# A hybrid attention, state-space and conv-FFN layer: all of the second modulation ahead of the query latents, and the state model's chunk kernels one block ahead

## Chip, cores and metric

One program runs on the 8 cores of one Trainium2 chip. Every core holds 64 of the 512 latent tokens, computes what it needs of the other tokens itself, and reads the same weights. The metric is the device time in microseconds of the slowest core. "DVE" is VectorE, "ACT" ScalarE, "POOL" GpSimd, "PE" TensorE, "SP" the queue that issues nearly all DMAs.

## What is computed

The reference, cut to what matters here (`x` 512 x 1024, `ctx` 256 x 1024, float32):

```python
mod = silu(c) @ w_mod + b_mod                 # 6 rows of 1024: shifts, scales, gates
h   = rmsnorm(x)*(1+sc1)+sh1                  # the same for ctx, with c_ctx
cq, ckv, kr, u, gl = split(h @ w_in)          # query latents, kv latents, rotary key, SSM input, gates
a = attention(q(cq), k(ckv, kr), v(ckv)) @ w_o_attn
s = glu(gelu(y(u)))                           # y: two scans over 768 tokens, 32 groups x 64 complex states
x = x + g1 * ((sigmoid(ga)*a + sigmoid(gs)*s) @ w_out)
x = x + g2 * conv_ffn(rmsnorm(x)*(1+sc2)+sh2) # up 1024->5632, 3-tap conv, silu gate, down 2816->1024
```

The scans are done in chunks of 8 tokens (96 chunks, in an order of its own for each core and direction). In a chunk the result is a product with a kernel of 15 x 16 taps (`Kf`, spread into `TTm`); between chunks a complex state is carried: chunk inputs times `BP` (`Win` once turned), rotated by a table `E`, scanned with a real decay, rotated back, and multiplied by `CP`. The 32 groups go in 4 blocks of 8, two groups to a partition set.

## The kernel before

Weights come as 84 panels of up to 1 MB, in the order of the list `STREAM`, loaded by SP one after the other into a ring of 6 slots of 8 KB per partition (5 once the query latents are in, 3 from the fifth gate panel on, since tables and attention tiles then lie where slots 3 to 5 were). `positions()` gives each panel its slot, and `load(n)` (L500 to L506) waits until the panel that was there is used. From panel 43 (`N_LATE`, the first `glu` panel) on, panels also go into `LATE` slots, each with the semaphore that frees its memory.

In order of time a core does this:

- **Modulation 1** on PE (`mod1_products`), the norm and the turning of x and ctx; then the kv latents (L1658), the SSM input `u`, the query latents `cq`, keys and values `ukv`, the queries `uq`, and 8 gate panels. Gates 5 to 7 stand between the turnings of the keys of two heads each (L1729).
- **Modulation 2** (`mod2_panel`, L1183): 16 panels, each two DVE instructions of 128 x 1024 that multiply a panel with `c_row` and accumulate. 11 panels are taken ahead of `cq`; panel 11 after the query statistics, 12 and 13 after the keys are ready, 14 while the keys are turned, 15 in two halves in the first heads of the attention.
- **DVE** between them: block 1's table `BP` (12 instructions, after panel 10), the query latents' statistics, for each of 12 `ukv` tiles an evacuation, a reduction and one instruction of block 1's `CP`, then the statistics of queries and keys, ending in `k_ready` (written by the second instruction on `ksb`).
- **POOL** meanwhile: powers `zp`, `BB` (once `in_b` has landed), `bp_table(0)`, `e_table(0)`, `e_table(1)`, `bp_table(2)`, `cp_table(0)`, then the query rotation (`q_ready`), `e_table(2)`, `cp_table(2)`, `e_table(3)`, and, when the attention is through, `bp_table(3)` and `cp_table(3)`. An `e_table` is 7 steps of 6 instructions, of 8 to 256 elements.
- **Attention**, 8 heads, PE, ACT and DVE in turns.
- **The state model**, a loop over 4 blocks. PE in block b: wait for `kf_ready` b; turn u in both directions (16 transposes, into banks 0, 1, 6 and 7), turn `BP` (`turn_bp`), the products of the chunk kernels of this block (`CP` with `bbd`, 32 matmuls, `t_mm`), the chunk states V (64 matmuls, `v_mm`), and `outputs(b - 1)` (80 matmuls, waits for the state and for `TTm`). DVE in block b: four products of V with `E`, `turn_outputs(b - 1)`, one subtract and one add, the scans, the reading out of the window (8 small products, 4 sums into `SBD`, `state_ready`), and last `chunk_kernels(b + 1)` (`kf_ready`). The scans are 16 instructions of 96 elements in block 0 (L1444) and 2 of 768 in the others (L1439), which use a table of decays that ACT writes when the block before has its state. SP sends each `Kf` to DRAM and reads it back in 8 DMAs as `TTm`.
- After block 3: `wo`, `outputs(3)`, the gelu, `glu`, `wout`, then 22 `up` and 11 `down` panels.

Of the kernel before, what the change touches and what calls it, by code (L numbers as in the profile page):

```python
# [55 lines left out]
STREAM = ["mod1"] * 6 + ["ckv", "kr"] + ["mod1"] * 2 + ["u"] * 2 + ["mod2"] * 11 \  # L56
    + ["cq"] * 2 + ["ukv"] + ["uq"] * 2 + ["gate"] * 3 + ["mod2", "gate"] * 3 + ["gate", "mod2", "gate", "mod2"] \
    + ["wo"] * 2 + ["glu"] * 4 + ["wout"] * 4 + ["up"] * KF + ["down"] * (KF // 2)
# [4 lines left out]
N_CQ, N_MID, N_LATE = STREAM.index("cq") + 2, STREAM.index("gate") + 4, STREAM.index("glu")  # L63

LATE = ((197.375, "v_mm", 2), (181.25, "state_ready", 8), (122, "u_group", 3 * NB), (130, "u_group", 3 * NB), (97, "v_mm", 3),
        (113, "y_mm", 2), (138, "v_mm", 4), (24, "y_mm", 3), (32, "y_mm", 3), (8, "state_ready", 16),
        (40, "y_mm", 4), (189.375, "y_mm", 4))
# [4 lines left out]
LATE_TURN = list(LATE_SLOTS)[:9] + [0, 2] + list(LATE_SLOTS)[9:]  # L72

GIVEN_BACK = (("mod1", 8), ("mod2", 11), ("u", 2),
              ("cq", 2), ("ukv", 1), ("uq", 2), ("gate", 5), ("mod2", 3), ("gate", 2), ("mod2", 1), ("gate", 1), ("mod2", 1),
              ("wo", 2))

LAST_MOD2 = [i for i, stage in enumerate(STREAM) if stage == "mod2"][-5:-3]


def positions():
# [6 lines left out]
    for n, stage in enumerate(STREAM):  # L88
# [5 lines left out]
        if n in LAST_MOD2:  # L94
            slots = [RING_MID, RING_MID + 1]
# [37 lines left out]
Y_BANK = (7, 7, 7, 1)  # L133
X1_BANK = (0, 1, 2, 5)
# [86 lines left out]
def build(nc, a, out):  # L221
    ctx = ExitStack()
    with ctx:
# [98 lines left out]
        btmp = at("btmp", 81, [P, PB * 8 * GC])  # L322
        E_kb = (177.25, 183.3125, 24, 8)
        E_ = [at(f"E{b}", kb, [P, 2, 8, NK]) for b, kb in enumerate(E_kb)]
# [4 lines left out]
        CP_kb = (67.25, 112, 30.25, 151.5)  # L329
# [16 lines left out]
        Pm = [at("Pm0", 108, [ROWS, NTOK]), at("Pm1", 43, [ROWS, NTOK])]  # L346
        PT = [at("PT0", 157, [P, NT, ROWS]), at("PT1", 46, [P, NT, ROWS])]
# [5 lines left out]
        utok_b = [at(f"utok_b{i}", kb, [NK, GB // 2 * L * GC]) for i, kb in enumerate((14, 65.25))]  # L353
# [141 lines left out]
        def _(sp):  # L495
            def load(n):
                if BEFORE[n] is not None:
                    used(sp, BEFORE[n])
                elif SLOT[n] in LATE_SLOTS:
                    _, name, count = LATE[SLOT[n] - LATE_SLOTS.start]  # L500
                    sp.wait_ge(given_back[name], count)
# [34 lines left out]
            for b in range(NB):  # L536
# [5 lines left out]
                if b:  # L542
                    sp.wait_ge(v_mm, b)
# [1476 lines left out]
```

## Time and profile before

| | |
|---|---|
| median of 3 runs | 465.29 us |
| the profiled execution's own time | 466.39 us |
| its span, slowest core (0) | 464.6 us; the 8 cores lie from 455.3 to 464.6 |
| PE busy | 366.4 us (79%) |
| DVE busy | 304.0 us (65%) |
| POOL busy | 235.0 us (51%) |
| ACT busy | 162.4 us (35%) |
| HBM read | 94.57 MB, 209 GB/s over the span |
| L1444, 16 scans of block 0, in the chain that ended last | 4.1% |
| `kf_scratch<-Kf`, in the same chain | 2.1% |

How to read it: the span runs from the first to the last instruction of one core; the time that is compared is longer than the span by what lies around it. Busy shares are means over stages with quite different limits, so the stage is what counts: which engine is never idle in it, and which wait ends last. A row of the timeline gives an instruction's start and duration, and in brackets how long its engine stood idle before it and what ended that.

### The profile page before, as it was taken

The page shows a single profiled execution, that of the slowest core. Times are in us where ns is not written, and L with a number is a line of the kernel's source. Part 1 is how long each engine was busy: PE and PEld are TensorE (multiplying, and loading weights), DVE is VectorE, ACT ScalarE, POOL GpSimd, SP SyncE. Part 2 cuts the span into 40 slices and gives each one's busy share as a digit, 9 for nine tenths or more (in the row PEclk, how much of TensorE's full clock was granted, in tenths as well). Part 3 has the DMA queues.
Part 4 walks back from the last instruction along what each step waited for, and adds up shares of the span by engine and source line. Part 5 has one row for each costly group of instructions (what it writes and reads, how often), then busy time and mean ns, then how long its engine had stood idle before and what let it go on. Part 6 is the DMA issues. An engine that isn't in the chain of part 4 may idle for free.

```text
span 464.6 us, 6848 instructions; the slowest of 8 cores (455.3 to 464.6 us)
## 1 busy us (share of the span) xinstructions
PE 366.4 (79%) x2487; PEld 242.8 (52%) x2487; DVE 304.0 (65%) x658; ACT 162.4 (35%) x362; POOL 235.0 (51%) x346
## 2 busy tenths in 40 slices
PE   1058799999999940979883039776988999999995
PEld 0046576544644620746773029724355788888731
DVE  6740639997199999658659999992324465666511
ACT  2664403211133200245672017311224266656410
POOL 1193899999899999899899970100100000000000
PEclk9999799999999995899998559987999799999999
DMA  8999699993532790468020006598999999999300
GB/s 239 319 344 316 168 315 336 300 326 127 174 133 90 271 334 29 148 179 257 8 53 6 0 13 147 135 299 231 335 340 336 336 339 340 305 300 316 115 0 24
DMA packets 22980, 97.35 MB, mean 210 GB/s; under 512 B 3584, under 2 KB 9568, under 8 KB 12962
## 3 DMA queue, kind: packets, MB, share of 16 engines
q1 hardware_dynamic: 22002, 95.20, 64.5%
q10 hardware_dynamic: 944, 1.70, 1.0%
q8 instruction: 20, 0.33, 0.3%
q14 instruction: 14, 0.11, 0.1%
HBM read 94.57 MB, written 2.33 MB: 209 GB/s over the span
## 4 chain that ended last, share of the span: by engine, by line
PE 35%; DVE 15%; DMA 4%; issue 3%; ACT 1%; SPq 1%; DVEq 0%; ACTq 0%
PE ps L1564 23%; DVE W L1444 4%; PE ps L1931 4%; DMA kf_scratch<-Kf 2%; DVE W L1077 2%; PE ps L1912 2%; DVE tmpA L1077 2%; DMA ring<-in_panels 2%; DVE tmpB L1077 1%; DVE SBD L1077 1%; PE ps L1740 1%; PE ps L1729 1%; PE ps L1857 1%; DVE smx L1349 1%; PE ps L1784 1%
## 5 line engine op out<-in xcount | busy, mean ns | idle before, releaser
L1183 DVE SCALAR_TENSOR_TENSOR ring<-ring,c_row 128x1024 f32<-128x1024 f32 x32 | 46.0, 1455 | 8.2 <-DMA ring<-in_panels 7.5
L1085 DVE SCALAR_TENSOR_TENSOR cv<-ps,VEC,cv 128x64 f32<-128x64 f32 x88 | 22.9, 281 | 33.7 <-ACT cv L1048 32.1
L1564 PE MATMUL ps<-ring,h2T 128*67 128x256 f32 x176 | 43.4, 391 | 0.3 <-DVE ring_lo L488 0.3
L1564 PE MATMUL ps<-ring,xnT 128*128 128x512 f32 x96 | 41.5, 592 | 0.0
L1564 PE MATMUL ps<-ring,hoT 128*66 128x256 f32 (+1 forms) x160 | 34.4, 373 | 3.7 <-DMA ring<-in_panels 3.7
L1784 PE MATMUL ps<-CP,SBD 128*10 128x128 f32 x256 | 11.9, 346 | 31.1 <-DVE SBD L1077 27.1
L641 POOL TENSOR_TENSOR E<-E,zp 128x256 f32<-128x256 f32 (+5 forms) x56 | 33.0, 589 | 4.4
L1564 PE MATMUL ps<-up_hi,h2T_hi 128*67 128x256 f32 x88 | 29.4, 334 | 2.9 <-DVE ring_lo L488 2.9
L1564 PEld LDWEIGHTS ps<-ring,hoT 128*66 128x66 f32 x160 | 22.3, 140 | 15.4 <-issue 5.6
L1564 PEld LDWEIGHTS ps<-ring,xnT 128*128 128x128 f32 x96 | 18.2, 190 | 22.1 <-issue 22.0
L1606 PE MATMUL ps<-ring,cs 128*32 128x256 f32 x128 | 10.3, 447 | 24.6 <-DMA ring<-in_panels 23.8
L1564 PEld LDWEIGHTS ps<-ring,h2T 128*67 128x67 f32 x176 | 23.6, 143 | 11.3 <-issue 1.1
L641 POOL TENSOR_TENSOR pt<-E,zp 128x256 f32<-128x256 f32 (+5 forms) x56 | 28.5, 509 | 0.0
L768 POOL TENSOR_TENSOR gdiag<-ident,modb 128x1024 f32<-128x1024 f32 x2 | 3.9, 1934 | 47.0 <-PE ps L1857 26.2
L1658 PE MATMUL ps<-kvw,xnT 128*128 128x288 f32 x96 | 25.4, 430 | 2.3 <-DVE xnT L1082 2.3
L488 DVE TENSOR_TENSOR ring_lo<-ring,up_hi 128x1024 fp32r<-128x1024 f32 x22 | 26.6, 1218 | 0.0
L1784 PEld LDWEIGHTS ps<-CP,SBD 128*10 128x10 f32 x256 | 8.3, 114 | 33.7 <-DVE SBD L1077 27.4
L1564 PE MATMUL ps<-ring_lo,h2T_hi 128*67 128x256 f32 x88 | 25.1, 285 | 0.0
L1564 PE MATMUL ps<-up_hi,h2T_lo 128*67 128x256 f32 x88 | 25.1, 285 | 0.0
L1658 PEld LDWEIGHTS ps<-kvw,xnT 128*128 128x128 f32 x96 | 19.4, 203 | 7.9 <-issue 2.3
L1039 ACT ACTIVATE Usb<-ps,row_scale 67x256 f32<-67x256 f32 x22 | 10.4, 471 | 37.2 <-PE ps L1564 37.2
L482 ACT ACTIVATE up_hi<-ring 128x1024 fp32r<-128x1024 f32 x22 | 23.1, 1049 | 0.0
(273 smaller groups left out, 896.5 us busy)
## 6 DMA issues: line engine op xcount, KB each, us to landing
ring<-in_panels SPq DMA_DIRECT2D x78, 1024.0 KB, 9.0
xall<-in_x SPq DMA_DIRECT2D x1, 2048.0 KB, 14.1
TTm<-kf_scratch SPq DMA_DIRECT2D x32, 64.0 KB, 2.7
u_scratch<-ust ACTq DMA_DIRECT2D x6, 256.0 KB, 5.5
ring<-in_panels SPq DMA_DIRECT2D x2, 768.0 KB, 10.6
ustage<-u_scratch SPq DMA_DIRECT2D x8, 192.0 KB, 4.1
ring<-in_panels SPq DMA_DIRECT2D x2, 576.0 KB, 5.3
xall<-in_ctx SPq DMA_DIRECT2D x1, 1024.0 KB, 18.1
```

Of the source, the lines that this page charges most:

```text
L482: act.activation(up_hi[f % 4][:, :], ring[SLOT[n]][:, PW // 2:], ACT.Copy).then_inc(up_hi_ready, 1)
L488: dve.tensor_tensor(ring_lo[SLOT[n]][:, PW // 2:], ring[SLOT[n]][:, PW // 2:], up_hi[f % 4][:, :].bitcast(F32), ALU.subtract).then_inc(up_ ...
L641: ch(pool.tensor_tensor(o_, x_.to_broadcast(shape), y_.to_broadcast(shape), ALU.mult))
L1039: act.activation(Usb[f % 3][:, :], own_bank("up", f)[0:ROWS + 1, 0:256], ACT.Identity, scale=row_scale[:, 0:1]).then_inc(up_read, 1)
L1077: return V_.tensor_tensor(o_, x_, y_, op)
L1085: return V_.scalar_tensor_tensor(out=o_, in0=x_, scalar=s, in1=y_, op0=op0, op1=op1)
L1183: ins = V_.scalar_tensor_tensor(out=w[:, i, :] if last else vjunk[:, :], in0=w[:, i, :], scalar=1.0, in1=c_[:, :], op0=ALU.mult, op1=ALU.m ...
L1444: ch(V_.tensor_tensor_scan(w, r8[:, 16 * d + m:16 * d + m + 1].to_broadcast([P, NK]), w, 0.0, ALU.mult, ALU.add))
L1564: ins = pe.matmul(out_, w_, x_, start=(first and i == 0), stop=(last and i == len(wx) - 1))
L1658: ins = pe.matmul(bank[t][:, 0:KVL + ROPE], xnT[:, k, P * t:P * t + P], kvw[:, k, :], start=k == 0, stop=k == KD - 1)
L1784: pe.matmul(bank[Y_BANK[b]][32 * m:32 * m + WIN, P * g2:P * g2 + P], SBD[r][:, d, m, g2, :], CP_[b][:, r, d, m, GC * (1 - d):GC * (1 - d) ...
L1931: ins = pe.matmul(bank[4][OWN * half:OWN * half + OWN, :], actT[:, k, :], w[:, kk, 512 * half:512 * half + 512], start=k == 0, stop=k == K ...
```

## The change

The order of work and of panels changes, and some tiles move; what is computed stays.

- `STREAM`: `mod2` panels 0 and 1 come ahead of the two `u` panels, and all 16 ahead of `cq`; the DVE takes panels 0 to 15 in a row (with the small kv statistics after panel 8), and adds the bias and makes `gain2` at once. The small constant loads, `in_b` among them, stand ahead of `u` in SP's order, so they now come after `mod2` 0 and 1, whose slots 2 and 3 are free when `mod1` panels 2 and 3 are used. The ring is 3 slots wide from the third gate panel on.
- `e_table` makes the tables of two blocks at once (`EE[0]`, `EE[1]`): 7 steps of 6 instructions, of 16 to 512 elements. POOL's order is now `bp_table(0)`, `e_table(0)`, `bp_table(2)`, `cp_table(0)`, queries, `e_table(1)`, `cp_table(2)`, and after the attention `cp_table(3)`, `bp_table(3)`.
- PE makes the chunk kernels one block ahead: those of block 0 before the loop, those of b + 1 in block b, between the turning of `BP` and V. u is turned in banks 0 and 1 for both directions, so the second direction waits for ACT to have copied the first (`u_evac`), and the turning in block b waits for `kf_ready` b + 1, since the kernels lie in the last 128 columns of the same banks.
- DVE reads the kernels of b + 1 in the middle of block b, after `turn_outputs(b - 1)`. All four blocks use the two long scans; the decays lie in two tiles, written a block earlier, block 0's after `e_ready` 2.
- SP reads `TTm` back under other waits (`y_mm`), and loads `glu` 1 and what follows after the last `TTm` rather than three of them after the third. `LATE` slots are given anew, and slots 3 to 5 of the ring are used again after block 3's state.

The core of the diff:

```diff
-STREAM = ["mod1"] * 6 + ["ckv", "kr"] + ["mod1"] * 2 + ["u"] * 2 + ["mod2"] * 11 \
-    + ["cq"] * 2 + ["ukv"] + ["uq"] * 2 + ["gate"] * 3 + ["mod2", "gate"] * 3 + ["gate", "mod2", "gate", "mod2"] \
-    + ["wo"] * 2 + ...
+STREAM = ["mod1"] * 6 + ["ckv", "kr"] + ["mod1"] * 2 + ["mod2"] * 2 + ["u"] * 2 + ["mod2"] * 14 + ["cq"] * 2 + ["ukv"] + ["uq"] * 2 \
+    + ["gate"] * 8 + ["wo"] * 2 + ...
...
@@ SP, the blocks
             for b in range(NB):
                 sp.wait_ge(kf_ready, b + 1)
                 sp.dma_start(kf_dram[b], Kf[:, :]).then_inc(kf_out, 16)
-                if b == NB - 1:
-                    load(N_LATE + 4)
                 sp.wait_ge(kf_out, 16 * b + 16)
-                if b:
-                    sp.wait_ge(v_mm, b)
+                if b == 1:
+                    sp.wait_ge(v_mm, 1)
+                if b >= 2:
+                    sp.wait_ge(y_mm, b - 1)
...
@@ ACT
+                if b == 0:
+                    act.wait_ge(e_ready, 2)
+                else:
+                    act.wait_ge(state_ready, 4 * max(b - 1, 1))
...
+            decays(0)
             for b in range(NB):
-                if b:
-                    diagonal_blocks(b)
+                if b + 1 < NB:
+                    diagonal_blocks(b + 1)
...
@@ DVE, block b
                 if b:
                     turn_outputs(b - 1)
+                if b + 1 < NB:
+                    chunk_kernels(b + 1)
...
-                if b:
-                    V_.wait_ge(decay_ready, 3 * b)
+                V_.wait_ge(decay_ready, 3 * b + 3)
                 for r in range(2):
-                    if b:
-                        w, decays = ...
-                        continue
-                    for d in range(2):
-                        for m in range(PB):
-                            w = W[:, r, d, m, :]
-                            ch(V_.tensor_tensor_scan(w, r8[...].to_broadcast([P, NK]), w, 0.0, ALU.mult, ALU.add))
+                    w, decays = ...
+                    ch(V_.tensor_tensor_scan(w, decays, w, 0.0, ALU.mult, ALU.add))
...
                 V_.wait_ge(state_ready, 4 * b + 4)
-                if b + 1 < NB:
-                    chunk_kernels(b + 1)
...
@@ PE
+            def kernels_of_chunks(b):
+                ...
+                        ins = product(bank[d][32 * m:32 * m + 32, T_COLS],
+                                      [(bbd[:, r, d, m, :], CP_[b][:, r, d, m, c0:c0 + P]) for r in range(2)])
+                ins.then_inc(t_mm, 1)
...
+            kernels_of_chunks(0)
             for b in range(NB):
-                if b:
-                    pe.wait_ge(kf_ready, b)
+                pe.wait_ge(kf_ready, b + 1)
                 for d in range(2):
                     pe.wait_ge(u_group, 3 * b + 1 + 2 * d)
+                    if d:
+                        pe.wait_ge(u_evac, 4 * b + 2)
...
                 pe.wait_ge(u_evac, 4 * b + 4)
+                if b + 1 < NB:
+                    kernels_of_chunks(b + 1)
```

## Rows read from the trace of the kernel before

**Rows 1.** Core list: span and mean granted TensorE clock.

```profile
core 0: 464.6 us, clock 0.924
...
core 4: 462.9 us, clock 0.937
```

**Rows 2.** Stretches of core 0: engines' busy us (instructions), granted clock, DMA share, GB/s.

```profile
101.30:113.10 11.80, 11.80 (x28) 5.13 (x27) 11.55 (x14) 0.60 (x1) 11.17 (x13) 1.00 0.54 184
...
113.10:126.30 13.20, 13.20 (x52) 8.00 (x51) 0.00 (x0) 2.33 (x8) 11.34 (x38) 1.00 0.39 124
...
238.60:274.20 35.60, 8.67 (x128) 7.73 (x126) 35.37 (x34) 6.18 (x11) 33.95 (x32) 0.67 0.09 15
```

**Rows 3.** Timeline, DVE: start, us, engine, line, operation, count, [idle before and releaser].

```profile
66.05 1.44 DVE L1183 SCALAR_TENSOR_TENSOR ring<-ring,c_row 128x1024 f32<-128x1024 f32 x1 [7.52 <-DMA ring<-in_panels]
...
88.72 1.23 DVE L1183 SCALAR_TENSOR_TENSOR ring<-ring,c_row 128x1024 f32<-128x1024 f32 x1
...
161.82 2.30 DVE L1183 SCALAR_TENSOR_TENSOR ring<-ring,c_row 128x1024 f32<-128x1024 f32 x1
...
184.12 1.77 DVE L1077 TENSOR_TENSOR ksb<-krg,stq 128x1536 f32<-128x1536 f32 x1
...
212.99 1.21 DVE L1183 SCALAR_TENSOR_TENSOR ring<-ring,c_row 128x1024 f32<-128x1024 f32 x1
```

**Rows 4.** Timeline, SP's queue, the table loads.

```profile
34.24 0.70 SPq L516 DMA_DIRECT2D Bld<-in_b  x1
```

**Rows 5.** Timeline, POOL, tables and queries.

```profile
48.26 0.62 POOL L571 TENSOR_TENSOR BB<-Bld,TMP 128x256 f32<-128x256 f32 x1 [6.87 <-DMA Bld<-in_b]
...
79.30 0.86 POOL L641 TENSOR_TENSOR E<-E,zp 128x8 f32<-128x8 f32 x1
...
133.82 1.42 POOL L715 TENSOR_TENSOR E<-E,pt 128x256 f32<-128x256 f32 x1
...
178.44 0.86 POOL L571 TENSOR_TENSOR qsb<-tq 66x128 f32<-66x128 f32 x2
```

**Rows 6.** Timeline, PE, from the modulation products to the last block.

```profile
40.31 1.07 PE L1606 MATMUL ps<-ring,cs 128*32 128x256 f32 x16
...
185.95 2.80 PE L1729 MATMUL ps<-ident,ksb 128*96 128x128 f32 x12 [5.47 <-DVE ksb L1077]
...
200.40 3.21 PE L1564 MATMUL ps<-ring,hoT 128*66 128x256 f32 x14 [1.64 <-DMA ring<-in_panels]
...
228.91 0.46 PE L1773 MATMUL ps<-ident,otok 66*128 66x66 f32 x4 [0.45 <-DVE otok L1081]
...
230.97 0.83 PE L1819 MATMUL ps<-order,utok 96*128 96x96 f32 x8
...
233.24 2.43 PE L1564 MATMUL ps<-CP,bbd 128*32 128x128 f32 x32 [0.78 <-issue]
...
237.63 0.83 PE L1847 MATMUL ps<-Ub,Win 128*64 128x96 f32 x16
...
317.93 1.90 PE L1784 MATMUL ps<-CP,SBD 128*10 128x128 f32 x32 [4.08 <-DMA TTm<-kf_scratch]
```

**Rows 7.** Timeline, DVE, first block, a long scan, the end of the last block.

```profile
238.58 0.96 DVE L1077 TENSOR_TENSOR W<-ps,E 128x768 f32<-128x768 f32 x1 [1.73 <-PE ps L1847]
...
243.21 1.36 DVE L1077 TENSOR_TENSOR W<-W,tmpB 128x768 f32<-128x768 f32 x1
...
244.61 19.26 DVE L1444 TENSOR_TENSOR_SCAN W<-r,W 128x96 f32<-128x96 f32 x16
...
269.08 5.11 DVE L1077 TENSOR_TENSOR SBD<-tmpA,tmpB 64x80 f32<-64x80 f32 x4
...
281.18 3.40 DVE L1439 TENSOR_TENSOR_SCAN W<-decay,W 128x768 f32<-128x768 f32 x2
...
311.20 1.05 DVE L1077 TENSOR_TENSOR SBD<-tmpA,tmpB 64x80 f32<-64x80 f32 x4
```

**Rows 8.** Timeline of core 4: outputs of the last block on PE.

```profile
318.55 1.17 PE L1784 MATMUL ps<-CP,SBD 128*10 128x128 f32 x32 [3.76 <-DMA TTm<-kf_scratch]
```

## What the change was predicted to do, before it was run

> **What bounds the kernel now.** The core list comes first: cores 0 and 4 are the slow ones, at clocks 0.924 and 0.937 [rows 1], so no single core is odd. Then the table of stretches. From 113.1 to 126.3 the DVE does nothing; from 238.6 to 274.2 DVE (35.4 of 35.6 us) and POOL (34.0) never rest, while PE works 8.7 us and its granted clock falls to a mean of 0.67 [rows 2]. The timelines then give the path of core 0. PE is busy without gaps in the two stretches from 101.3 to 126.3 [rows 2]; after the query panels DVE holds it: the keys are ready at 185.9, PE turns them from 185.95 [rows 3, 6], the attention's output is turned at 229.4 [rows 6], V of block 0 ends at 238.5 [rows 6], and the first and the last of the four states end at 274.2 and 312.3 [rows 7]. PE waits for the last `TTm` until 317.93, 4.1 us of that idle [rows 6]. Behind it 142 us of PE-paced work follow that the change does not touch. So the change is worth what it takes off the path up to the last `outputs`.
>
> Two facts on DVE and POOL carry most of the sum. Each of block 0's 16 scans of 96 elements takes 1.20 us (19.26 in all), about what one of POOL's table instructions takes (33.95 us for 32, 1.06 each, gaps aside), while a scan eight times as long, with POOL idle, takes 1.7 [rows 2, 7]. A modulation half takes 1.21 when it finds the way free and 2.30 beside POOL's larger instructions [rows 3]. I read this as the two engines taking turns, one instruction each. The four sums into `SBD` say the same: 5.11 us in block 0, 1.05 in block 3 [rows 7].
>
> **The sum**, for core 0, against its span of 464.6 us.
>
> *(a) Modulation off the late DVE path: -7.5.* Panel 11 stands in front of the key statistics: 1.2 + 2.3 = 3.5 [rows 3]. Panels 12 and 13 (4.9 us) ran while PE had turnings and a gate panel to do, and free nothing. With five panels fewer among the gates, PE's 1.6 us wait for gate 7 goes [rows 6]. The two halves of panel 15 lie between the first row maxima, on the attention's chain: 2 x 1.2 = 2.4 [rows 3]. The bias instructions are covered by PE in both kernels.
>
> *(b) The same panels put in front: +2.5.* Five panels are 12.3 us at 1.23 a half. DVE can start at 58.5 rather than 66.05, as panel 0 then has landed (it waited 7.52 us for it [rows 3]), and it idles 13.2 us ahead of the `cq` statistics [rows 2]. Together these are room for 20.7 us. But the next panels come behind `u`, at one per 3.1 us (1 MB at some 340 GB/s), from about 69.5; the last then lands near 113, is used at 115, and the 12 instructions for `BP` (11.8 us, now ending at 113.1 [rows 2]) end near 127.5, 1.2 late. The statistics that follow meet POOL's instructions of 512 elements in place of 256, some 1.3 more. Bounds: 0, if DVE keeps its room, and 7, if ten of the added halves run at 2.3 rather than 1.2 and half of that finds no cover. The queues: SP sends the small loads at about 41.9 (the `mod1` 3 product ends at 41.4) instead of 34.24 [rows 4, 6], so `in_b`, which POOL waited for until 48.26 [rows 5], comes up to 7.7 later. POOL has the two early `e_table`s, 84 instructions in 56 us from 79.3 to 135.2 [rows 5], replaced by 42; most of those took the length of a DVE instruction, not their own, so half the count gives that back. I take q ready at about 178 as now (179.3 [rows 5]); the keys, on DVE, end at 186.0 - 3.5 + 2.5 = 185. That is a cover of 6 us for POOL.
>
> *(c) Opening of the state model: +4.9.* From the turned attention output to the end of V(0) it is 9.1 us [rows 6]. New on PE's way: the read of the kernels by DVE (0.9), the wait of the second direction for ACT's copies (0.8), the kernels of block 1 ahead of V (2.43, as the row for block 0 [rows 6]), hand-overs 0.8. Bounds 3.2 (the PE instructions and one hand-over) and 7.
>
> *(d) Block 0 on DVE: -12.7.* From 35.7 us (238.5 to 274.2 [rows 6, 7]) to: four products with V 3.5, kernels of block 1 1.3, subtract and add 2.45, two scans of 1.75 with a wait of 0.9 each 5.2, reading out 5.2, sums 5.1 [rows 7], hand-overs 0.3; that is 23.0. POOL still has 24 instructions, at least 25 us by the mean of 1.06 [rows 2] and more with DVE's turns, from about 224 on (it ended at 179.3 with the queries [rows 5], 42 `E` instructions and 12 for `CP` follow), so nearly all of block 0 stays beside it. No row has a long scan beside POOL: below, 1.75 (no wait), above, 1.75 + 1.36 (the longest of a neighbouring instruction [rows 7]). That is 3.5 to 6.2 for the two; I take the middle. The Trainium skill, "VectorE: DVE Perf Modes", section on the TRN2 errata, says that the SBUF latency is paid per instruction, so that "many small tiles pay it per-tile"; by that the 1.2 us would be the short scans' own, the two long ones would cost 3.5, and the sum would come out 1.7 lower. The trace speaks for the neighbour: with POOL idle the four sums, small as they are, take 0.26 each and not 1.28 [rows 7].
>
> *(e) Blocks 1 to 3: +1.0.* They now last 38.1 us (274.2 to 312.3 [rows 7]), paced by DVE. Afterwards PE can turn u(b + 1) only when DVE has read kernels b + 2: u 0.8, ACT's copy 0.8, u 0.8, `BP` 1.8, kernels 2.4, V 4 x 0.7 (a quarter's 0.83 less the overlap) make 9.5 by the rows of block 0 [rows 6], against 7.3 of DVE work left in the block: subtract and add 1.8, two scans 3.4, reading out 1.0, sums 1.05 (the scans and the sums [rows 7]). So blocks 1 and 2 gain a wait of about 2.3 less the 0.9 moved, and block 3, which has no kernels to make, none. Bounds -1.2 and +9, if all PE work here runs at the lower clock.
>
> *(f) The last outputs: -5.5.* Kernel 3 leaves DVE a block earlier, so `TTm` is in DRAM and back long before the state. `outputs(3)` follows its state at once, instead of 312.3 to 317.9 [rows 6, 7]; `wo`, which now ends at 313.9 (317.93 less the 4.08 idle [rows 6]), is ready to start once `turn_outputs(2)` is done, some 7 us ahead of the state, and ends about with it. On core 4 the idle time is 3.8, and `outputs(3)` already ran at the higher clock (1.17 against 1.90 for its first 32 matmuls [rows 6, 8]), so I count 4 there. The `glu` loads, later by a block, have some 15 us before they are used; that costs nothing, as the DMA queues are empty then.
>
> Total: -7.5 + 2.5 + 4.9 - 12.7 + 1.0 - 5.5 = -17.3, so core 0 spans 447.3 us; core 4, from 462.9 [rows 1] by 15.8, 447.1. The profiled execution's own time was 466.4, 1.8 over its span, and the median of the runs, 465.3, is 1.1 under that. I forecast 448.5 us and round the small differences up to **449.0**, 3.5% faster.
>
> **Rivals.**
>
> *R1: DVE arrives late at `cq`.* If modulation stays beside POOL's instructions throughout, 28 halves from 69.5 at 2.05 end at 127, and `BP` at 139 instead of 126.3. For it: panels beside POOL's block table already run at 2.3 [rows 3]. Against: beside the small `E` steps they took 1.23 [rows 3]. The keys come 12.7 instead of 2.5 late: 449 + 10 = 459.
>
> *R2: the block loop is set by the PE-DVE-PE round.* The idle PE drops to the lower clock (0.67 in the long stretch [rows 2]) and each round costs 3 us more than I give: 449 + 9 = 458. Against: DVE's long wait is gone, so PE is busier.
>
> *R3: slower, by POOL.* The place is q ready. POOL starts up to 7.7 late behind `in_b`, and if all 42 instructions of the double table last two DVE turns, 2.1 us, they take 88 us instead of the 56 of now [rows 5]: 40 late, less the 6 of cover. Then everything behind comes 34 later: 449 + 34 = 483. It decides from a lateness of about 32, where the time passes 474.6. Against: the first one, beside modulation, took 0.86 and the last, of 256 elements, 1.42 [rows 5].
>
> *R4: the two long scans and the freed clocks give more than I allow;* (b), (c) and (f) at their favourable ends: 441 to 443.
>
> **How the numbers follow.** Forecast (442 to 456) 0.70; R1 0.12, R2 0.10, R3 0.04, R4 0.04. Own range of the forecast: b to e at half their bounds, 443 to 456. To leave at most 2 in 10 outside, the range takes in R1 and R2: 442 to 460. 2% of the median is 9.3 us, about what a measurement can tell from no change. Faster than 456.0: 0.70 + 0.04, and about a fifth of R1 and R2, 0.78. Within 2%: 0.17. Slower: 0.05.
>
> **What would show it.** Right, if: DVE's modulation ends near 115 and the keys near 185; the first DVE instruction on V comes about 14 us after the attention output is turned; the 2 scans of block 0 last 2.2 to 3.1 each; the blocks last 23, 13, 14 and 12 us; no wait for `TTm` is left; V-to-end is as before. (a) is wrong if PE waits for `qsb` rather than `ksb`. The forecast fails if `BP` ends after 132 or the last `SBD` after 306.

## Result, and the profile after

The changed kernel takes 459.2 us (median of 4 runs, 458.7 to 461.0) where the kernel before, beside it, takes 465.2. The ratio is 0.989 with a 95% interval of 0.985 to 0.993, so it is 1.1% faster, which is within 2%. I had forecast 449.0, or 3.5% faster. The time lies inside the range of 442 to 460, at its upper end. The ratio, like those below, leaves out executions that a lower granted clock on one die had made clearly longer. The profiled execution took 458.7 us by its own time, and its slowest core is core 0, as in [rows 1].

The core list after:

```profile
core 0: 456.9 us, clock 0.933
...
core 4: 454.2 us, clock 0.940
```

Where core 0's 7.7 us come from (464.6 to 456.9), with the marks of [rows 6, 7] against the same marks after:

| stretch | before | after | difference | predicted |
|---|---|---|---|---|
| start to turned attention output | 229.4 | 235.6 | +6.2 | -5.0 (a, b) |
| to V(0) complete | 9.1 | 14.0 | +4.9 | +4.9 (c) |
| block 0 | 35.7 | 20.1 | -15.6 | -12.7 (d) |
| blocks 1 to 3 | 38.1 | 43.9 | +5.8 | +1.0 (e) |
| last `outputs` | 10.1 | 2.4 | -7.7 | -5.5 (f) |
| the rest | 142.2 | 140.9 | -1.3 | 0 |

Core 0 is the extreme core of the kernel before in some of these rows, so the same marks over all eight cores of the two traces belong beside it. The turned output comes at 228.7 to 233.1 before and at 233.1 to 235.6 after, 3.7 later in the median and not 6.2. The stretch to the first product with V is 9.2 on all cores before; after, it is 14.1 on cores 0, 3 and 4, 15.3 on core 7 and 16.8 to 16.9 on the other four. Block 0 takes 35.2 to 35.7 before; after, it takes 20.0 on cores 0, 3 and 4 and 18.0 to 19.2 on the rest. Blocks 1 to 3 take 37.8 to 38.1 before and 40.8 to 43.9 after. The last outputs start 0.7 to 5.7 after their state before, core 0 latest, and 0.0 to 0.1 after it now.

The first row has the wrong sign, and the row of blocks 1 to 3 is well above its forecast. **The front first.** Timeline of DVE, core 0 (start, us, instruction, idle time before and releaser):

```profile
60.60 1.74 DVE L1183 SCALAR_TENSOR_TENSOR ring<-ring,c_row 128x1024 f32<-128x1024 f32 x1
...
74.33 1.30 DVE L1183 SCALAR_TENSOR_TENSOR ring<-ring,c_row 128x1024 f32<-128x1024 f32 x1 [7.42 <-DMA ring<-in_panels]
...
79.76 2.17 DVE L1183 SCALAR_TENSOR_TENSOR ring<-ring,c_row 128x1024 f32<-128x1024 f32 x1
...
121.36 1.52 DVE L1183 SCALAR_TENSOR_TENSOR ring<-ring,c_row 128x1024 f32<-128x1024 f32 x1
...
124.54 0.68 DVE L1077 TENSOR_TENSOR BP<-BB,LP 128x512 f32<-128x512 f32 x1
...
140.45 1.63 DVE L1077 TENSOR_TENSOR BP<-BP,btmp 128x512 f32<-128x512 f32 x1
...
150.31 0.47 DVE L1081 TENSOR_SCALAR V<-ps,rl 128x256 f32<-128x256 f32 x1
...
192.64 1.80 DVE L1077 TENSOR_TENSOR ksb<-krg,stq 128x1536 f32<-128x1536 f32 x1
```

The first four halves run at 60.6 to 66.9, the next panel is waited for until 74.3, then nine of the next ten halves take 2.0 to 2.3, beside POOL's block table, and the last half ends at 122.9, not 115. Block 1's table `BP` then takes 17.5 us where it took 11.8 [rows 2], and V starts at 150.3. The keys are ready at 194.4 instead of 185.9 [rows 3].

So 18.5 us at the start of V are 8.5 at the keys. The 12 tiles of `ukv` take 2.1 more, but from their end to the keys it takes 23.1 us instead of 35.2. Panel 11 is 3.5 of that. The rest is in the small statistics, 5.8 us for those of the queries instead of 8.1, and 10.6 for those of the keys up to `ksb` instead of 16.8. One instruction of them, before and after:

```profile
172.05 1.51 DVE L1077 TENSOR_TENSOR stk<-stk,stq 128x48 f32<-128x48 f32 x1
```

```profile
184.74 0.38 DVE L1077 TENSOR_TENSOR stk<-stk,stq 128x48 f32<-128x48 f32 x1
```

The late front on the other engines, POOL's first table instruction and PE's wait for DVE:

```profile
57.06 0.62 POOL L565 TENSOR_TENSOR BB<-Bld,TMP 128x256 f32<-128x256 f32 x1 [13.28 <-DMA Bld<-in_b]
```

```profile
150.84 4.63 PE L1537 MATMUL ps<-ring,ckv 128*128 128x512 f32 x5 [14.16 <-DVE V L1081]
```

POOL starts its tables at 57.1, not 48.3 [rows 5], so its block table (71.1 to 93.4) now lies beside the modulation. PE stands 14.2 us for DVE where it had no gap before [rows 2]. The stretches of core 0 after (us, then busy us of PE, PEld, DVE, ACT and POOL with their instructions, granted clock, DMA share, GB/s):

```profile
124.50:142.10 17.60, 12.18 (x48) 7.04 (x46) 17.34 (x13) 3.18 (x11) 16.97 (x13) 0.93 0.95 276
142.10:150.30 8.20, 0.00 (x0) 0.00 (x0) 7.77 (x13) 0.00 (x0) 7.89 (x8) 0.50 0.01 4
...
249.70:269.70 20.00, 12.22 (x128) 11.04 (x128) 19.72 (x24) 6.72 (x11) 18.73 (x13) 0.73 0.16 33
269.70:313.60 43.90, 36.32 (x480) 28.12 (x480) 36.01 (x71) 16.30 (x34) 3.41 (x1) 0.81 0.54 151
```

In the first, DVE and POOL issue 13 instructions each in 17.6 us: they alternate, one for one. In the second PE has nothing to do and its granted clock is 0.50, the 1.2 GHz level. In the last one DVE is busy 36.0 of 43.9 us; before, it was busy 37.2 of 38.1.

**The blocks.** Timeline of DVE, blocks 0 to 3:

```profile
252.30 0.95 DVE L1077 TENSOR_TENSOR W<-ps,E 128x768 f32<-128x768 f32 x1
...
254.94 1.85 DVE L1077 TENSOR_TENSOR W<-W,tmpB 128x768 f32<-128x768 f32 x1
256.82 5.22 DVE L1419 TENSOR_TENSOR_SCAN W<-decay,W 128x768 f32<-128x768 f32 x2
...
266.75 2.94 DVE L1077 TENSOR_TENSOR SBD<-tmpA,tmpB 64x80 f32<-64x80 f32 x4
...
276.69 3.41 DVE L1419 TENSOR_TENSOR_SCAN W<-decay,W 128x768 f32<-128x768 f32 x2
...
287.58 0.96 DVE L1077 TENSOR_TENSOR W<-ps,E 128x768 f32<-128x768 f32 x1 [5.41 <-PE ps L1829]
...
302.45 0.96 DVE L1077 TENSOR_TENSOR W<-ps,E 128x768 f32<-128x768 f32 x1 [1.35 <-PE ps L1829]
```

and of PE, for blocks 1 and 2:

```profile
254.20 1.54 PE L1810 MATMUL ps<-order,utok 96*128 96x96 f32 x8 [4.62 <-DVE Kf L1085]
256.42 1.51 PE L1810 MATMUL ps<-order,utok_b 96*128 96x96 f32 x8 [0.67 <-ACT U L907]
257.72 3.62 PE L1780 MATMUL ps<-ident,BP 128*128 128x128 f32 x16
261.27 3.02 PE L1537 MATMUL ps<-CP,bbd 128*32 128x128 f32 x32
...
274.98 0.88 PE L1810 MATMUL ps<-order,utok 96*128 96x96 f32 x8 [1.42 <-DVE Kf L1085]
...
313.64 1.06 PE L1761 MATMUL ps<-CP,SBD 128*10 128x128 f32 x32
```

The 16 scans of 19.26 us [rows 7] are two of 5.22 in all. PE waits for DVE's `Kf` ahead of every u, turns `BP` in 3.62 us instead of the 1.9 of block 0 before, and DVE waits 5.41 and 1.35 for V. `outputs(3)` starts with the state, with no wait for `TTm`.

### The profile page after: what moved, and what is told of

Its sections match the earlier page's. It is cut to its first block, busy times and chain, and to the rows that moved or that the text cites. A ratio compares the mean times of both kernels' runs of the same rounds, so it can differ in the third digit from the quotient of the medians.

```text
span 456.9 us, 6759 instructions; the slowest of 8 cores (451.8 to 456.9 us)
## 1 busy us (share of the span) xinstructions
PE 375.1 (82%) x2487; PEld 251.1 (55%) x2487; DVE 293.6 (64%) x644; ACT 165.2 (36%) x365; POOL 223.0 (49%) x258
## 4 chain that ended last, share of the span: by engine, by line
PE 44%; DVE 9%; issue 2%; ACT 2%; DVEq 0%; ACTq 0%
PE ps L1537 26%; PE ps L1913 4%; PE ps L1713 2%; PE ps L1829 2%; PE ps L1780 2%; PE ps L1894 2%; DVE W L1419 2%; DVE W L1077 2%; PE ps L1702 1%; DVE tmpB L1077 1%; PE ps L1810 1%; PE ps L1761 1%; DVE tmpA L1077 1%; PE ps L1839 1%; PE ps L1722 1%
## 5 line engine op out<-in xcount | busy, mean ns | idle before, releaser
L1183 DVE SCALAR_TENSOR_TENSOR ring<-ring,c_row 128x1024 f32<-128x1024 f32 x32 | 50.0, 1583 | 9.9 <-DMA ring<-in_panels 9.4
L1537 PE MATMUL ps<-ring,h2T 128*67 128x256 f32 x176 | 42.2, 383 | 0.3 <-DVE ring_lo L482 0.3
L1537 PE MATMUL ps<-ring,ckv 128*128 128x512 f32 x48 | 24.2, 663 | 14.2 <-DVE V L1081 14.2
L1579 PE MATMUL ps<-ring,cs 128*32 128x256 f32 x128 | 10.6, 455 | 25.7 <-DMA ring<-in_panels 24.9
L638 POOL TENSOR_TENSOR pt<-E,zp 128x512 f32<-128x512 f32 (+5 forms) x28 | 28.7, 1024 | 0.0
L1537 PEld LDWEIGHTS ps<-ring,hoT 128*66 128x66 f32 x160 | 22.3, 140 | 11.1 <-issue 1.1
L763 POOL TENSOR_TENSOR gdiag<-ident,modb 128x1024 f32<-128x1024 f32 x2 | 5.3, 2654 | 45.5 <-PE ps L1810 26.7
L1537 PEld LDWEIGHTS ps<-ring,ckv 128*128 128x128 f32 x48 | 9.9, 213 | 27.1 <-DVE V L1081 15.0
L1039 ACT ACTIVATE Usb<-ps,row_scale 67x256 f32<-67x256 f32 x22 | 10.3, 470 | 36.1 <-PE ps L1537 36.1
L476 ACT ACTIVATE up_hi<-ring 128x1024 fp32r<-128x1024 f32 x22 | 23.1, 1048 | 0.0
L638 POOL TENSOR_TENSOR E<-E,zp 128x512 f32<-128x512 f32 (+5 forms) x28 | 20.7, 741 | 2.2
## 6 DMA issues: line engine op xcount, KB each, us to landing
xall<-in_ctx SPq DMA_DIRECT2D x1, 1024.0 KB, 16.9
```

What stands on the lines that cost most here:

```text
L476: act.activation(up_hi[f % 4][:, :], ring[SLOT[n]][:, PW // 2:], ACT.Copy).then_inc(up_hi_ready, 1)
L638: ch(pool.tensor_tensor(o_, x_.to_broadcast(shape), y_.to_broadcast(shape), ALU.mult))
L1039: act.activation(Usb[f % 3][:, :], own_bank("up", f)[0:ROWS + 1, 0:256], ACT.Identity, scale=row_scale[:, 0:1]).then_inc(up_read, 1)
L1183: ins = V_.scalar_tensor_tensor(out=w[:, i, :] if last else vjunk[:, :], in0=w[:, i, :], scalar=1.0, in1=c_[:, :], op0=ALU.mult, op1=ALU.m ...
L1537: ins = pe.matmul(out_, w_, x_, start=(first and i == 0), stop=(last and i == len(wx) - 1))
L1579: ins = pe.matmul(bank[6 + p % 2][g:g + 32, 0:256], cs[:, k, :], w[:, k, :], start=k < 4, stop=k >= 4)
```

## Experiments

How to compare them: the granted clock differs from chip to chip and from one execution to the next. On some cores it stands at 0.81 from about 60 to 200 us, on others it starts at 1.00 and falls to about 0.8 later, and cores with a mean near 0.90 take 6 to 12 us longer than those at 0.93 and up. So beside the ratios I give the median span of the single cores whose mean clock was 0.93 or more (after: 0.933 to 0.951), and of those near 0.90, over all executions of a kernel (near 0.90, groups of 4 cores or fewer are left out, and above, groups of under 4; where it says none, no ratio was formed):

| kernel | ratio to before (interval) | span, clock 0.93 and up (n) | span, clock near 0.90 (n) |
|---|---|---|---|
| before, beside the experiments | | 458.5 (70) | 466.8 (142) |
| after, first time | 0.989 (0.985 to 0.993) | 455.0 (32) | |
| after_again | none | 454.5 (26) | 461.9 (14) |
| f1 | 0.983 (0.979 to 0.987) | | 459.1 (32) |
| f2 | 0.989 (0.985 to 0.994) | 448.5 (4) | 460.9 (44) |
| f3 | none | 445.9 (12) | 457.9 (36) |
| a1 | 0.998 (0.995 to 1.000) | | 465.0 (78) |
| d1 | none | 453.6 (16) | 463.3 (12) |
| b3 | 0.970 (0.957 to 0.984) | 451.4 (24) | 457.5 (8) |
| c1 | 0.974 (0.964 to 0.984) | 449.9 (26) | 458.0 (17) |
| d2 | 0.980 (0.973 to 0.987) | 450.9 (25) | |
| b4 | 0.973 (0.965 to 0.981) | 447.6 (34) | |
| c2 | 0.960 (0.950 to 0.969) | 442.4 (26) | |
| c3 | 0.952 (0.946 to 0.957) | 439.1 (32) | |

**First question: what made the front late?** My theory after the result was T, that DVE and POOL take turns and POOL's tables, later than before, now lie beside the modulation and DVE's table. The rival A was that the panels simply arrive later than I worked out.

**f1_tables_first.** The condition under which SP issues the small loads:

```diff
-                if n == N_OF["u"][0]:
+                if n == N_OF["mod2"][0]:
```

> The changed kernel with the small loads that POOL's block table needs sent ahead of the first mod2 panel instead of behind the second. Theory T (the late table is what stretches the modulation: it now lies beside the panels and DVE and POOL take turns): POOL's BB starts near 50 instead of 57.06, its table is through near 87 instead of 93.4, some three halves fewer run at 2.0 to 2.3, V of the cq stage starts at 147 instead of 150.3, the keys come near 192 instead of 194.4, and the time falls by 2 to 3 us to about 456.5. Rival A (arrival of the panels sets it: DVE idled 7.4 us for panel 2): V starts at 150 to 151 and the time stays at 459.

POOL's first table instruction, core 0:

```profile
48.43 0.62 POOL L565 TENSOR_TENSOR BB<-Bld,TMP 128x256 f32<-128x256 f32 x1 [7.13 <-DMA Bld<-in_b]
```

The table is through at 79.8. The spans near clock 0.90 fall by 2.8 against after_again, the size that T expected. But T's way there is not what the trace shows. The modulation ends at 122.1 in the mean of the eight cores, and at 122.4 in after, and no fewer halves take 2 us, 8 to 14 on a core against 6 to 12. What shrinks is DVE's table `BP` behind them, to 12.6 to 16.0 us from 17.0 to 18.5, since POOL is through with its first double `E` table at 131.6 on core 0 instead of 141.5, and the keys are ready earlier, at 189.8 to 192.1 instead of 192.2 to 194.4. The end of `BP`, 138.1 in the mean, is 3.6 before that of after, but only 0.6 before that of the four low-clock cores of after_again. V's start (149.3) says nothing here, since at that clock PE gets to it no sooner, as a1 shows below.

**f2_five_panels_narrow.** For panels 11 to 15, `w[:, i, 0:8]` and `c_[:, 0:8]` in place of all 1024 columns, so the kernel leaves out nearly all the work of five panels, and keeps their loads and waits.

> The changed kernel with mod2 panels 11 to 15 multiplied on 8 columns instead of 1024 (their loads and waits stay; five panels of modulation are left out). Theory D (DVE's own occupancy in front is what made it late): ten halves of 1.3 to 2.0 us go, V of the cq stage starts near 137 instead of 150.3, keys near 182 instead of 194.4, time about 448. Rival A (the panels arrive too late, DVE only waits for the last ones): V starts no earlier than 147, time 456 or more.

The profiled execution had two cores at full clock, 0 and 1. There the last half still ends at 121.2 and 117.8 (122.9 and 123.2 after), with 14.3 and 20.2 us of waits for panels; V starts at 149.8 and 146.1 (150.3 and 152.3 after), where D expected 137. So D is wrong on what delays V: most of the time that five panels take DVE is hidden behind their arrival, which my sum had set some 3 us too early. But A is not right either, as it left the time at 456 or more. The keys come at 190.3 and 186.7 instead of 194.4 and 193.7, and the four cores at full clock span 448.5, 6.0 less than after_again. POOL shows why; with ten long halves fewer beside it, its first double `E` table ends 10 to 11 us sooner, and it waits for DVE's query statistics. On core 0 after, and on core 0 of f2:

```profile
139.94 1.59 POOL L712 TENSOR_TENSOR E<-E,pt 128x512 f32<-128x512 f32 x1
```

```profile
130.21 1.60 POOL L712 TENSOR_TENSOR E<-E,pt 128x512 f32<-128x512 f32 x1
...
174.92 1.54 POOL L565 TENSOR_TENSOR qsb<-qsb,qst 66x768 f32<-66x768 f32 x1 [5.97 <-DVE qst L1085]
```

So the moved panels are not free. Their price is paid by POOL, and it comes back at the keys. On the cores near 0.90 f2 saves only 1.0.

**f3_no_early_tables.** POOL fills `BP` 0 and the first double `E` by `memset` instead of `bp_table(0)` and `e_table(0)`, so the kernel leaves out these tables.

> The changed kernel in which POOL fills BP of block 0 and the first double E table by plain fills (these two tables are left out). Theory T (turns between DVE and POOL stretch the modulation and DVE's block table): halves of the modulation fall from a mean of 1.58 to 1.25 us, DVE's own block table from 17.5 to about 8 us, V of the cq stage starts near 132 instead of 150.3, keys near 178, time about 447 or less. Rival A (panel arrival): halves fall the same way but DVE then waits for panels; the last half ends at 113 or later, V starts at 135 or later, and only the block table's 9 us are gained.

DVE, core 0, the first and the last of the 12 instructions of `BP`:

```profile
113.43 0.69 DVE L1080 TENSOR_TENSOR BP<-BB,LP 128x512 f32<-128x512 f32 x1
...
120.91 0.69 DVE L1080 TENSOR_TENSOR BP<-BP,btmp 128x512 f32<-128x512 f32 x1
```

With POOL idle the table takes 8.2 us in place of 17.5 on cores 0 to 5 (on cores 6 and 7 POOL is already at `bp_table(2)`, and it takes 16.1), a half of the modulation 1.27 in place of 1.58 in the mean. The last half ends between 113.1 and 121.0, with 13 to 19 us of waits for panels. So both theories hold for a part. The halves gain little, because the panels arrive when they arrive; the 9 us of the table are pure lengthening by POOL. The statistics behind it gained nothing in this trace, since they again lay beside POOL (9.0 us on core 0). At full clock the span falls by 8.6, where T expected 12 and A 9; no core of this trace had the full clock throughout, so V's start at full clock (T 132, A 135 or later) is not shown.

**a1_before_without_panel15.** On the kernel before, a `memset` of 2 columns in place of the two halves, so the kernel leaves out one panel of modulation.

> The kernel before, with the two halves of mod2 panel 15 in the attention left out (one panel of modulation is not computed). By the prediction's step they lie on the attention's chain: the turned output comes 2.4 us earlier and the time falls by 2.4. Rival: the first heads catch up behind them, the turned output comes less than 0.6 earlier, and the time is the same within 0.6.

0.998, or 1.1 us, is between the two, and no core profiled here had the full clock:

```profile
100.00:120.00 20.00, 20.00 (x40) 8.47 (x39) 14.60 (x18) 1.79 (x3) 18.39 (x31) 0.81 0.40 144
120.00:140.00 20.00, 20.00 (x56) 10.46 (x55) 0.00 (x0) 1.83 (x5) 18.02 (x35) 0.81 0.21 49
```

The cores near 0.90 give 2.0, against the 467.0 of the kernel before on the same chip. The two traces at full clock lie between as well: from the first row maximum to ACT's copy of the turned output it took 21.9 to 23.9 us on the eight cores before, with panel 15, and 21.6 to 21.7 after, without it: 0.3 less on core 0, 2.3 less on core 3, 1.1 in the mean. In a1 it takes 21.8 to 22.3. So the heads behind panel 15 catch up on some cores and not on others, and its price stays open between 0.3 and 2. The rows above show something else: at 0.81 PE is busy throughout, DVE idles 26.85 us ahead of the query statistics, and V starts at 150.7 in the kernel **before** as well (a1 differs from it only behind the keys). At that clock the late front of the changed kernel costs nothing.

**Second question: do the table's place and the round through `Kf` account for the rest?** The changed kernel ran along as a control, since the chip was another one.

> The changed kernel itself, run beside the next three on one chip, because the chips differ: on the chip of the first four experiments the granted clock stood at 0.81 from 60 to 200 us and PE, not DVE, set the start of V. If this chip grants the full clock there, 0.989 of the kernel before and V from 147 to 153 on all cores; if 0.81, about 0.98 and V from 149 to 151 in both.

On its cores 4 to 7 V starts from 147.4 to 151.3, as expected. Cores 0 and 1 had 0.81 in front and start V at 152.7 and 152.1, 1 to 2 us above what was expected; cores 2 and 3 had 1.00 up to 100 us, start V at 148.6 and 144.2, and fell to about 0.8 only behind it.

**d1_table_in_turnings.**

```diff
-            (12 instructions of BP(1) between mod2 and cq)
+            def bp1_part(i): ...              # the same, one at a time
             for h in range(H):
                 ...kT[h]...
+                if h % 2:
+                    for i in range(3):
+                        bp1_part(3 * (h // 2) + i)
```

> The changed kernel with DVE's block table BP(1) (12 instructions, 17.5 us beside POOL) moved from between the modulation and the query statistics to between the turnings of the keys, three behind each second head. Theory (DVE late at cq set the front): at full clock V starts near 136 instead of 150.3, the keys are ready near 182 (POOL's queries allow no less than 181), the turnings take 1 to 3 us more, the time is 10 us below the changed kernel. Rival (POOL's chain and panel arrival set it): keys no earlier than 191, time the same. Where the granted clock is 0.81 in front, V starts at 149 in any case and the time is the same or 1 to 2 above.

On core 4 V starts at 135.5 (theory: 136) and the keys are ready at 185.6. But the span falls by 0.9 only. PE of core 4, the first heads of the attention:

```profile
210.57 0.59 PE L1728 MATMUL ps<-ident,Pm 66*128 66x66 f32 x6 [3.13 <-ACT Pm L892]
211.00 2.47 PE L1719 MATMUL ps<-kT,qT 96*66 96x384 f32 x4
```

The last three instructions, behind head 7, hold the first row maximum, PE idles 3.13 us, and the scores of the next heads take 2.47 and 2.77 us in place of 1.46.

**d2_nine_in_turnings** leaves nine of them there and puts three into DVE's wait for V(0).

> As d1, but only nine of the twelve table instructions lie between the turnings of the keys, and the last three in DVE's wait for V(0). In d1 V started at 135.5 as expected and the keys were ready at 185.6, but the three instructions behind the last head delayed the first row maximum by 1.7 us, PE idled and its first heads ran at the lower clock (score matmuls 2.77 us a head instead of 1.46). Theory (DVE's work ahead of the first row maximum gave the gain back): on cores at full clock the attention takes 17 us again instead of 19.8, block 0 starts 4 to 5 us before d1, near 244, and the span is near 448. Rival (the attention is slower because the chain POOL-DVE changed elsewhere): attention stays at 19 to 20 and the span at 453.

PE of core 4:

```profile
208.16 0.59 PE L1733 MATMUL ps<-ident,Pm 66*128 66x66 f32 x6 [0.96 <-ACT Pm L892]
208.58 1.46 PE L1724 MATMUL ps<-kT,qT 96*66 96x384 f32 x4
```

The attention takes 16.8 us again (first to last copy of `PT`), and DVE copies the first `Win` at 228.2 on core 4, 5.5 before the changed kernel. The span falls by 3.6 against after_again, to 450.9 instead of the expected 448: the opening takes 16.6 us from there to V(0), not 13.5. Both lengths stand side by side in the first trace of after, 13.5 on cores 0, 3 and 4 and 16.2 to 16.3 on cores 1, 2, 5 and 6, and in that of after_again.

**b3_kernels_behind_V.** Bank 6 for the kernels, no wait for DVE ahead of u, and:

```diff
                 ins.then_inc(v_mm, 1)
+                if b + 1 < NB:
+                    kernels_of_chunks(b + 1)
                 if b:
                     outputs(b - 1)
```

DVE reads the kernels, and turns the outputs of b - 1, behind the scans.

> The changed kernel with the chunk kernels of block b + 1 made behind V(b) in a bank of their own, and read by DVE behind the scans: u(b) no longer waits for DVE, and V no longer for the kernels. Theory (the round PE-DVE-PE set blocks 1 to 3 and the opening): V(0) comes 4.5 earlier after the turned output (14.0 to 9.5), blocks 1 to 3 take 40 or less instead of 43.9, the time is 6 to 7 us below the changed kernel. Rival (PE's own work at the lower clock sets the blocks): the opening gives its 4.5 and the blocks stay at 43 to 44, time 4 to 5 below.

The opening gives 2.5 (first `Win` copy to first product with V, 13.5 to 11.0), blocks 1 to 3 give 2.2 (43.9 to 41.7), block 0 takes 2.0 more, since its sums meet POOL now (4.8 in place of 2.9), and the span at full clock falls by 3.1. That is less than either theory had. What DVE, PE and ACT of core 0 wait for in block 2:

```profile
281.76 0.96 DVE L1077 TENSOR_TENSOR W<-ps,E 128x768 f32<-128x768 f32 x1 [3.23 <-PE ps L1830]
```

```profile
277.35 1.55 PE L1830 MATMUL ps<-U,Win 128*64 128x96 f32 x16 [2.58 <-ACT Win L973]
```

```profile
275.69 0.27 ACT L898 ACTIVATE Yall<-yturn 128x80 f32<-128x80 f32 x1 [3.66 <-DVE yturn L1376]
```

It is a wait that I had made: ACT's copy of old outputs stands ahead of its copies of `Ub` and `Win`, and waits for DVE's scans.

**b4_act_order** moves `window_outputs(b - 2)` on ACT behind the copies of `Win`.

> As b3, but ACT copies the outputs of block b - 2 behind its copies of u and Win instead of ahead of them. In b3 ACT stood 3.66 and 3.34 us behind DVE's turned outputs, PE 2.58 and 2.26 behind ACT's Win, and DVE 3.23 and 2.67 behind V. Theory (the round now goes through ACT's queue): DVE's two waits fall below 1 us, blocks 1 to 3 take 37 to 38 instead of 41.7, the span falls by 4 against b3. Rival (PE's clock): PE falls to the lower clock and the blocks stay above 40.

Blocks 1 to 3 take 36.9 us on core 5 (36.1 to 38.1 on the eight), and DVE has no wait for V left in them. Core 5, DVE's first product of block 2, and then the stretch of blocks 1 to 3 (columns as above):

```profile
280.19 0.96 DVE L1077 TENSOR_TENSOR W<-ps,E 128x768 f32<-128x768 f32 x1
```

```profile
268.10:305.00 36.90, 30.75 (x480) 22.95 (x480) 36.10 (x71) 15.36 (x34) 2.42 (x1) 0.95 0.39 115
```

The span falls by 3.8 against b3. With the waits gone the granted clock of this stretch is 0.95 (0.92 on the same core after, 0.81 on core 0), and PE does the work in 30.8 us. Core 0 of b4 had 0.86 in this stretch and took 36.1 us all the same, so it is not the clock that sets the blocks here. Whether the waits had lowered the clock in after is not shown.

**Both repairs.** c1_both is d1 with b3; c2_d2_b4 is d2 with b4; c3_d2_b4_f1 adds f1.

> Both edits together. If they are independent, the sum of the two gains: at full clock 16 us below the changed kernel, near 443; at 0.81 in front 6 below it.

> d2 and b4 together. Sum of both: cores at full clock span 440 to 442 (the changed kernel 454), cores at a granted clock of 0.90 about 450; time 0.96 to 0.97 of the kernel before. If the gains don't add up, 446 and 455.

> c2 with the small loads of POOL's block table ahead of the first mod2 panel as in f1. POOL's table then ends near 80 instead of 93 and POOL is 10 us ahead; the modulation ends where it did (panel arrival), V starts within 2 us of c2's. Theory: the keys hang on DVE and PE, so the same time within 1 us. Rival: POOL's lead takes the pairs of turns out of the query statistics, 2 to 3 us less.

c1 missed its 443: 449.9 at full clock, since the loss in the attention and ACT's wait are both in it. c2 comes to 442.4, just above the 440 to 442 expected, 12.1 below after_again. c3 comes to 439.1, another 3.3 lower, so here the rival is right: POOL's lead brings the rotated queries at 172 to 174 in place of 178 to 180 and the keys at 180 to 182 in place of 185 to 187. It is the fastest version, 443.1 us against 467.0 of the kernel before beside it. Its core list:

```profile
core 0: 439.4 us, clock 0.953
...
core 4: 437.9 us, clock 0.953
```

## Why the forecast missed, point by point

**(a) and (b), predicted -5.0, measured +6.2: the main miss.** The step that failed is (b), "the 12 instructions for `BP` end near 127.5" and "some 1.3 more" for the statistics behind them. They ended at 142.1, and V started 18.5 us later than before and not 2.5. The 16.0 us between are 7.9 for the modulation (122.9 instead of 115), 6.7 from there to the end of `BP` and 1.4 for the statistics.

- The last panel was to be used at 115. With DVE's own share small (f2, f3) the last half ends between 113 and 121, at 118 in the middle: 3 us from the arrival of the panels. The other 5 are then the halves' own time on DVE beside POOL.
- The bias and `gain2`, which (a) called covered by PE, now stand in front of the table: 1.6 us.
- The turns: I gave the table its old 11.8 us though the `E` instructions beside it had grown from 256 to 512 elements, and the statistics 1.3 more. They took 17.5, and 8.2 where they had 5.5. f3, with POOL idle, has 8.2 for the table. With 5.7 and 2.7 this is the largest part.
- POOL's table was late by `in_b`, 8.8 us, and I priced that only on POOL's side: its cover of 6 us up to q ready. f1 and c3 put this lateness at 2.8 to 3.3 us of the span. They show it in the table `BP` behind the modulation and in the keys, and not in the halves, as many of which still take 2 us in f1.

The rest of the front went better than booked, for a reason that no term had. From V's start to the keys it was 10.0 us less and not 3.5, since the small statistics met less of POOL, and this hides half of the miss. q was ready at 186.4, not at 178; PE waited for `ksb` all the same.

R1 was nearly this mechanism, and gave 459 with a chance of 0.12. That 459.2 was measured is partly luck: R1 had the halves end at 127, `BP` at 139 and the keys 12.7 us late, where they were 8.5 late, and the other stages were to come out as forecast. I held against R1 that halves beside the *small* `E` steps took 1.23, but had sized it on the halves and not on the table behind them, which meets the large steps. What would have told: in [rows 3] a half next to POOL's instructions of 576 elements already took 2.30, and the double `E` table ends in steps of 512.

Also in (a): the 2.4 us of panel 15 gave 0.3 on core 0. The gate wait of 1.6 went as said. d2 gives a measure of (a) with the table off the way, which is more than (b) had asked for: the first copy of `Win` comes 2.5 us ahead of the kernel before on core 0, 5.4 on core 4 (228.2 and 233.6) and 3.3 in the mean of the eight, where (a) and (b) together had said 5.0 for core 0.

**(c), predicted +4.9, measured +4.9 on core 0.** The forms were right (DVE's read, ACT's copies, the kernels of block 1). The size is in part luck, as on five cores the stretch grew by 6.1 to 7.7. b3 then showed what part of it can be had back: 2.5.

**(d), predicted -12.7, measured -15.6.** The mechanism held, the size was low. The two long scans took 5.22, as taken (5.2). The middle of the stated bounds, 3.5 and 6.2, would have been 4.9; the 5.2 came from a wait of 0.9 for each scan. The sums took 2.94 in place of 5.1, the reading out 4.7 in place of 5.2, and the kernels of block 1 0.9 in place of 1.3, since POOL is in DVE's way for a part of the block only. The rule of the Trainium skill that I weighed, "VectorE: DVE Perf Modes", TRN2 errata section, by which the short scans' 1.2 us is their own, would have had 3.5 for the two; blocks 1 to 3 show 3.40 to 3.41 with POOL idle, block 0 shows 5.22 beside it, so the neighbour decides here.

**(e), predicted +1.0, measured +5.8 (2.7 to 5.8 over the cores), inside the bounds of -1.2 to +9.** The sum itself was off: two waits of 2.3 less 0.9 each are 2.8, not 1.0. Beyond that the failed step is the round of 9.5 us: I took PE's durations from block 0 before, at whatever clock they had. Measured are 3.62 for `BP` (1.8), 1.51 for the second u (0.8) and 3.0 to 3.15 for the kernels (2.4), and the waits for `Kf` ahead of u, 4.62, 1.42 and 2.64. R2 had the mechanism with 9 us; it was worth about 5. b4 shows that the round can be taken apart: 36.9 us, below the 38.1 of the kernel before.

**(f), predicted -5.5, measured -7.7.** No wait for `TTm` is left, and the outputs ran at the higher clock, 1.06 us for 32 matmuls in place of 1.90 [rows 6]; core 4 had 1.17 already before [rows 8].

So (d) and (f) gave 5.1 us more than forecast, the rest of the path another 1.3, and (a), (b) and (e) took 16.0 away. The difference between forecast and result is that, 9.6 us on core 0's span.

What stays open: why the opening of the state model takes 13.5 us on some cores and 16.3 on others in one and the same execution. Block 0 behind it is then 2 us shorter, so about 1 us of this is left at its end. And a1 was to price panel 15 by itself and left it between 0.3 and 2.

## What to carry to other kernels

When work is moved ahead on DVE, price it beside what POOL will be doing at its new time, not beside what POOL does now, and price the instructions *behind* it as well: here five of the moved panels cost V's start 0.5 and 6.2 us on the two cores where it could be read (f2), while the table after them was stretched by 5.7. Price the other engine too, since POOL loses time in such turns as well: 10 to 11 us by the end of its table, and 4 to 7 us of that came back at the keys. A late small load has two prices, the wait of the engine that needs it and the new neighbours of everything that it shifts. And where an engine is made to wait in a round of three, look at what stands in front in each queue: 3.8 us of the span hung on the place of one 0.27 us copy on ACT.

## What the runs showed of the hardware

**Which DVE instructions POOL lengthens.** Products that read V from PSUM took 0.95 beside POOL (252.30 above) and 0.96 without it (287.58). The sum `W<-W,tmpB`, of the same 768 elements with both inputs in SBUF, took 1.85 beside POOL and 0.95 alone; a `BP` instruction 1.4 to 1.6 and 0.69, a half 2.0 to 2.3 and 1.23. Two full inputs in SBUF are not needed for it, though: a `TENSOR_SCALAR` of `cqs` took 0.67 us beside POOL's instructions of 256 elements and 1.50 beside those of 512. Core 1 of the kernel before, and core 1 of f1:

```profile
132.65 0.67 DVE L1081 TENSOR_SCALAR cqs<-cqs,own_st 66x384 f32<-66x384 f32 x1
```

```profile
148.90 1.50 DVE L1081 TENSOR_SCALAR cqs<-cqs,own_st 66x384 f32<-66x384 f32 x1
```

Reads of PSUM and the `TENSOR_REDUCE` of `krg` (0.35 in every trace) are not lengthened. The Trainium skill, "GPSIMD Engine Reference", section Specifications, says that GpSimd shares its SBUF interfaces with VectorE, and that they collide where VectorE's instruction has two SBUF inputs or runs in a two-port mode. The traces agree for two inputs and for PSUM; in which mode the `TENSOR_SCALAR` ran no trace shows. So the place for POOL's tables is beside DVE's reads of PSUM.

**The granted clock, by pairs of cores.** Spans of one kernel differ by 6 to 12 us between cores at 0.94 and at 0.90 (8.3 before, 7.4 after), and many of the latter have a steady 0.81 from 60 to 200 us. The two levels part by pairs: in the trace of d1 cores 0, 1, 4 and 5 have 1.00 from 60 to 100 us and cores 2, 3, 6 and 7 have 0.83 or 0.84. In 33 of the 186 die readings of this case's 93 executions one pair of a die has a mean clock below 0.92 and the other above, and cores 0 and 1, 2 and 3, 4 and 5, 6 and 7 never part. With it the same change is worth something else: before to after is 4.0 us at full clock and 4.9 near 0.90, and V's start differs by 18.5 us in the one (core 0), and in the other by less than 2 (149 to 152.5 in a1, 152.1 and 152.7 on cores 0 and 1 of after_again). The Trainium skill, "TensorE: Matmul & The Clock Gate", Part 1, has a limit of 13/16 that takes a whole die when several of its cores run dense matmuls. 0.81 is that figure; that it takes the whole die is not what these executions show, and with all eight cores at the same work many had 1.00 in that stretch.
